# One layer of a hybrid diffusion trunk on one core: delta projections regrouped, experts chosen tile by tile, weight loads split over two stages

**Trace summary.** One profiled execution on the slowest core, in us unless ns is written; L12 is line 12 of the kernel. 1 busy time (PEld: TensorE's weight loads), 2 busy tenths in 40 slices (PEclk: granted clock), 3 DMA queues, 4 the chain that ended last, 5 costly groups with the idle time before them and its releaser, 6 DMA issues. The chain is left out here.

```text
span 3048.1 us, 47227 instructions
## 1 busy us (share of the span) xinstructions
PE 2760.5 (91%) x18415; PEld 1515.1 (50%) x18415; DVE 1294.7 (42%) x1842; ACT 637.8 (21%) x1150; POOL 552.3 (18%) x554
## 2 busy tenths in 40 slices
PE   4999979999998987879999999999759999999996
PEld 3544478899844445554444444445424444343342
DVE  2566655555466436660388321113422322232221
ACT  4222233333222136661000111002200000000000
POOL 0111145555311000000000000000012332232322
PEclk7999989999999999999999999999879999999998
DMA  6110000000001000003022223112356999968622
GB/s 231 28 28 28 0 8 1 1 1 1 22 21 48 0 14 0 0 0 76 25 80 73 73 73 117 31 29 85 133 231 212 396 341 376 398 248 328 219 81 74
DMA packets 187802, 314.78 MB, mean 103 GB/s; under 512 B 13264, under 2 KB 125287, under 8 KB 187335
## 3 DMA queue, kind: packets, MB, share of 16 engines
q1 hardware_dynamic: 172519, 289.53, 26.4%
q0 software_dynamic: 15168, 23.60, 3.5%
HBM read 295.13 MB, written 22.41 MB: 104 GB/s over the span
## 5 line engine op out<-in xcount | busy, mean ns | idle before, releaser
L2344 PE MATMUL p_gate_up<-w_unit,rowsT 128*32 128x512 f32 x4672 | 520.2, 596 | 30.0 <-DVE rowsT L2400 19.2
L1731 PE MATMUL p_gate<-hT,w_gate 128*128 128x512 f32 x768 | 342.0, 598 | 7.1 <-DVE region L1855 5.7
L2344 PEld LDWEIGHTS p_gate_up<-w_unit,rowsT 128*32 128x32 f32 x4672 | 153.5, 111 | 352.5 <-issue 302.5
L1002 PE MATMUL p_w<-hT,w_c 128*128 128x512 f32 (+1 forms) x704 | 264.0, 536 | 7.5 <-ACTq L219 7.5
L2358 PE MATMUL p_y<-w_unit,hiddenT 128*32 128x256 f32 x4672 | 265.6, 379 | 1.2 <-DVE hiddenT L2410 1.2
L1731 PEld LDWEIGHTS p_gate<-hT,w_gate 128*128 128x128 f32 x768 | 144.0, 191 | 183.0 <-issue 181.1
L2396 DVE STREAM_TRANSPOSE rows_turned<-rows 128x256 f32<-128x256 f32 x74 | 33.0, 446 | 457.6 <-PE p_gate_up L2344 450.7
L2358 PEld LDWEIGHTS p_y<-w_unit,hiddenT 128*32 128x32 f32 x4672 | 154.1, 110 | 130.1 <-issue 42.8
L1249 POOL TENSOR_TENSOR masked<-lt,const 128x512 f32<-128x512 f32 x140 | 175.9, 1272 | 144.9 <-PE p_a L1292 92.5
L1002 PEld LDWEIGHTS p_w<-hT,w_c 128*128 128x128 f32 x704 | 134.7, 191 | 133.9 <-issue 121.0
L2381 ACT ACTIVATE sigmoid<-p_gate_up 128x256 f32<-128x256 f32 x73 | 28.0, 383 | 789.0 <-PE p_gate_up L2344 789.0
(11 more groups left out here) (336 smaller groups left out, 3711.3 us busy)
## 6 DMA issues: line engine op xcount, KB each, us to landing
w_unit<-in_w_gate SPq DMA_DIRECT2D x128, 512.0 KB
w_unit<-in_w_up SPq DMA_DIRECT2D x128, 512.0 KB
w_unit<-in_w_down SPq DMA_DIRECT2D x128, 512.0 KB
w_b<-in_w_mod SPq DMA_DIRECT2D x32, 512.0 KB
w_gate<-in_w_in SPq DMA_DIRECT2D x24, 512.0 KB
region<-in_w_mod SPq DMA_DIRECT2D x4, 2048.0 KB
w_c<-in_w_in SPq DMA_DIRECT2D x16, 512.0 KB
w_branch<-in_w_branch SPq DMA_DIRECT2D x24, 256.0 KB
```

The source lines that it names most:

```text
L1002: last = nc.tensor.matmul(p_w[i % 4][:, 0:size], w[n][:, c, :], k.hT[:, c, at:at + size], start=(c == 0), stop=(c == KD - 1))
L1731: last = nc.tensor.matmul(p_g[half][:, :], wg[i][:, c, :], k.hT[:, c, CTX + at:CTX + at + 512], start=(c == 0), stop=(c == KD - 1))
L2344: last = nc.tensor.matmul(p_gu[part, :].rearrange("p (m c r) -> p m c r", m=2, r=BLK), xT[:, c, :], unit[:, :, j], start=(c == 0), stop=(c ...
```

**Old kernel.**

- median of 3 runs: 3049.96 us (3048.33 to 3051.09)
- the profiled execution: 3049.85 us
- its span, first to last instruction: 3048.1 us
- PE busy: 2760.5 us (91%)
- DVE, ACT, POOL busy: 1294.7, 637.8, 552.3 us
- moved by DMA: 314.78 MB, 103 GB/s in the mean

**Reference program.**

```
p_lat = modulate(x, norm1_w, sh1, sc1) @ w_in          # 1024 latent tokens, D = 1024
p_ctx = modulate(ctx, norm1_w, csh1, csc1) @ w_in[:, :CTX_COLS]   # 256 context tokens, a prefix
ya = diff_attn_branch(...); yb = conformer_conv(...); yc = gdn_branch(p_lat, p_ctx, ...)
x = x + g1 * merge_branches((ya, yb, yc), gates, w_branch, w_out)
h2 = modulate(x, norm2_w, sh2, sc2)
x = x + g2 * moe_ffn(h2, router_w, router_bias, w_gate, w_up, w_down)

def gdn_prepare(cols, conv_w, a_log, dt_bias):          # the delta branch's inputs, 4 heads
    q, k, v = split(silu(depthwise_conv(cols[..., :3 * C_WIDTH], conv_w)), 3)
    q = l2_normalize(q) * C_HEAD_DIM ** -0.5;  k = l2_normalize(k)
    beta = sigmoid(cols[..., o:o + 8])
    g = -exp(a_log) * softplus(cols[..., o + 8:] + dt_bias)
    return q, k, v, g, beta

def route(h, router_w, router_bias):
    scores = sigmoid(h @ router_w)                      # 16 experts in 4 groups of 4
    grp = (scores + router_bias).reshape(-1, 4, 4)
    best = argmax(top_k(grp, 2)[0].sum(-1))             # one group ...
    expert = best * 4 + top_k(grp[best], 2)             # ... and two experts in it
    w = scores[expert];  return expert, w / w.sum()
```

**Change tried.**

1. In `delta_in`, beta and decay come first, ahead of the loop over heads. Their weights are padded with zeros to 32 columns, and 4 channel groups are multiplied side by side into four groups of 32 partitions; a matmul with `pick` adds the four and turns the result. The end of the stage has nothing after the last head.
2. q is projected, convolved, normed and scaled for the latent tokens alone (10 chunks a head in place of 11); its sums of squares are two matmuls of 512 columns in place of three of 428. There are five banks in place of four; beta shares the bank of the sums.
3. In `project_out`, DVE chooses the experts of a tile in 20 steps (`choose`): those of the tile before between xn and h2T of a tile, and those of the last tile after the loop. `route` has no ranks left. The first tile stands ahead of the loop.
4. In `route`, the tables take 16 matmuls each in place of 64, into four partial tables, which ACT copies and one `pick` matmul adds. POOL gathers the first block's rows there, and DVE turns them there.
5. SP issues 9 units of weights in `route` and the other 11 at the start of `experts`.

```diff
@@ prepare: SP, DVE
+                sp.wait_ge(s("beta_padded"), 1)
+                sp.dma_start(k.w_beta[:, :, 0:16], dr["w_in"][0, :, C_BETA:C_BETA + 16]...
...
+                nc.vector.memset(k.w_beta[:, :, :], 0.0).then_inc(s("beta_padded"), 1)
@@ delta_in
-    SPANS = [(0, 428), (428, 428), (856, 428)]
+    PARTS = [CHUNKS[1:], CHUNKS, CHUNKS, CHUNKS[1:]]
+    FIRST = [0, 2, 5, 8, 10]
+    LO = [LAT, 0, 0]
+    SPANS = [[(LAT, 512), (LAT + 512, 512)], [(0, 428), (428, 428), (856, 428)]]
...
+                pe.wait_ge(s("beta_loaded"), 16)
+                for i, (at, size, _) in enumerate(CHUNKS):
+                    for c in range(KD // 4):
+                        for j in range(4):
+                            last = nc.tensor.matmul(p_w[i][32 * j:32 * j + 32, 0:size], w16[:, 4 * c + j, :],
+                                                    k.hT[:, 4 * c + j, at:at + size], start=(c == 0),
+                                                    stop=(c == KD // 4 - 1))
+                    last.then_inc(s("beta_rows"), 1)
+                for t in range(TOK // P):
+                    pe.wait_ge(s("beta_rows_stored"), 1 if t < 2 else 2 if t < 6 else 3)
+                    last = nc.tensor.matmul(p_b[:, 16 * t:16 * t + 16], bT[:, t * P:(t + 1) * P], k.c("pick")[:, 0:16],
+                                            start=True, stop=True)
+                last.then_inc(s("beta_projected"), 1)
                 with pe.Fori(0, HEADS) as it:
...
-                for i, (at, size, _) in enumerate(CHUNKS):
-                    for c in range(KD):
-                        last = nc.tensor.matmul(p_w[i][0:16, 0:size], w16[:, c, :], k.hT[:, c, at:at + size],
-                                                start=(c == 0), stop=(c == KD - 1))
-                    last.then_inc(s("beta_rows"), 1)
@@ project_out: DVE
+                def choose(ps, it):
+                    ps.after("logits")
...
+                    ch.run(V.tensor_tensor(biased[:, :], score, k.rows[:, 16:32], ALU.add))
+                    ch.run(V.tensor_tensor(pairs[:, :, :, :], b4.unsqueeze(3).to_broadcast([P, 4, 4, 4]),
+                                           b4.unsqueeze(2).to_broadcast([P, 4, 4, 4]), ALU.is_ge))
...
+                    ch.run(V.tensor_scalar(score, more[:, :], wsum[:, 0:1], None, ALU.mult))
...
+                    V.tensor_scalar(xn[:, :], x1[:, :], rinv[:, 0:1], None, ALU.mult).then_inc(s("xn"), 1)
+                    if not first:
+                        choose(ps.step(1), it + -1)
                     ps.after("turned")
...
+                tile(0, True)
+                with dve.Fori(1, SEQ // P) as it:
+                    ch.enter(it + -1, 2 + 20)
+                    tile(it, False)
+                ch.leave(SEQ // P - 1)
+                choose(Pass(s, dve, SEQ // P - 1, per), SEQ // P - 1)
@@ route
-                for u in range(UNITS):
+                for u in range(UNITS_AHEAD):
                     load_unit(k, sp, u)
...
-                        for j in range(4):
-                            last = nc.tensor.matmul(bank[BLK * j:BLK * j + BLK, 0:N_BLK], val[:, i, t, :],
-                                                    in_blk[:, i, t, :], start=(n == 0), stop=(n == 2 * NT - 1))
-                    last.then_inc(s("tables"), 1)
+                        i, t, j = n // NT, n % NT, n % 4
+                        last = nc.tensor.matmul(bank[BLK * j:BLK * j + BLK, 0:N_BLK], val[:, i, t, :], in_blk[:, i, t, :],
+                                                start=(n < 4), stop=(n >= 2 * NT - 4))
+                    last.then_inc(s("parts"), 1)
+                    pe.wait_ge(s("parts_stored"), m + 1)
+                    nc.tensor.matmul(p_sum[m][:, 0:N_BLK], k.c("pick"), part[:, :], start=True, stop=True) \
+                        .then_inc(s("tables"), 1)
...
+                pool.wait_ge(s("rows_known"), 1)
+                nc.gpsimd.tensor_copy(k.row_x[:, :], k.block_row[:, 0:1]).then_inc(k.exp_signals("row_x"), 1)
+                pool.wait_ge(k.exp_signals("row_x"), 1)
+                gather_rows(k, pool)
...
+                turn_rows(k, dve, ch, 0)
@@ experts
+                for u in range(UNITS_AHEAD, UNITS):
+                    load_unit(k, sp, u)
...
-                gather(0)
...
-                turn_x(0)
```

More of the change, by code:

```diff
@@ L65 @@
 CONST["spare"] = CONST["token"] + SEQ // P
-CONST_W = CONST["spare"] + 1
+CONST["later"] = CONST["spare"] + 1
+CONST["second"] = CONST["later"] + 16
+CONST["first"] = CONST["second"] + 4
+CONST_W = CONST["first"] + 4
 def constant_table():
@@ L102, in constant_table @@
     t[:, CONST["token"]:CONST["token"] + SEQ // P] = i[:, None] + P * np.arange(SEQ // P) - SEQ
+    four = np.arange(4)
+    t[:, CONST["later"]:CONST["later"] + 16] = (four[:, None] < four[None, :]).reshape(1, 16)
+    t[:, CONST["second"]:CONST["second"] + 4] = four - 1
+    t[:, CONST["first"]:CONST["first"] + 4] = four - 2
     t[:, CONST["spare"]] = 4 * (SEQ + i % BLK) + i // BLK
@@ L963, in delta_in @@
         ea = k.sb(st, "exp_a_log", [P, 8])
[L964 removed]
+        p_w = [k.ps(st, f"p_w{i}", [P, 512]) for i in range(5)]
         p_s = k.ps(st, "p_sum", [P, 1536])
[L966 removed]
+        p_b = p_s[:, 0:160]
         def before(ps, name, n):
@@ L981, in _ @@
                     src = [w_in_tile(dr, it * P + C_Q + BW * n) for n in range(4)]
-                    for n, last in enumerate((2, 5, 8, 10)):
+                    for n, last in enumerate((1, 4, 7, 9)):
                         ps.after_last("projected", last)
@@ L1036, in _ @@
                 credit(s, act, per, "raw", "z_sigmoid", "sigmoid", "squared", "rooted")
+                for i, (at, size, _) in enumerate(CHUNKS):
+                    act.wait_ge(s("beta_rows"), i + 1)
+                    nc.scalar.activation(bT[:, at:at + size], p_w[i][:, 0:size], ACT.Copy) \
+                        .then_inc(s("beta_rows_stored"), 1)
+                act.wait_ge(s("beta_projected"), 1)
+                nc.scalar.activation(k.beta[:, :, :], p_b.rearrange("p (t n) -> p t n", t=10)[:, :, 0:8],
+                                     ACT.Sigmoid).then_inc(s("beta_done"), 1)
+                act.wait_ge(s("decay_in"), 1)
+                nc.scalar.activation(zb[:, :, :], zb[:, :, :], ACT.Exp).then_inc(s("decay_exp"), 1)
+                nc.scalar.activation(ea[:, :], k.rows[:, 0:8], ACT.Exp).then_inc(s("decay_exp"), 1)
+                act.wait_ge(s("decay_exp"), 2)
+                nc.scalar.activation(zb[:, :, :], zb[:, :, :], ACT.Ln, bias=1.0).then_inc(s("decay_ln"), 1)
                 with act.Fori(0, HEADS) as it:
@@ L1073, in _ @@
                     for i in range(2):
-                        ps.after("projected", 9 + i)
+                        ps.after("projected", FIRST[3] + i)
                         ps.after_last("z_done", i)
-                        nc.scalar.activation(k.zsig[:, i, :], p_w[(9 + i) % 4][:, :], ACT.Sigmoid) \
+                        nc.scalar.activation(k.zsig[:, i, :], p_w[(FIRST[3] + i) % 5][:, :], ACT.Sigmoid) \
                             .then_inc(s("z_sigmoid"), 1)
@@ L1939, in project_out @@
         rinv = k.sb(st, "inverse", [P, 1])
+        biased = k.sb(st, "biased", [P, N_EXP])
+        pairs = k.sb(st, "pairs", [P, 4, 4, 4])
+        less = k.sb(st, "less", [P, N_EXP])
+        more = k.sb(st, "more", [P, N_EXP])
+        pair_g = k.sb(st, "group_pairs", [P, 4, 4])
+        less_g = k.sb(st, "group_less", [P, 4])
+        more_g = k.sb(st, "group_more", [P, 4])
+        gsum = k.sb(st, "group_sum", [P, 4])
+        wsum = k.sb(st, "weight_sum", [P, 1])
         p_o = k.ps(st, "p_out", [P, D])
@@ L2049, in _, with tile @@
+                def tile(it, first):
                     ps = Pass(s, dve, it, per)
@@ L2111, in route @@
         p_wt = k.ps(st, "p_block_weights", [P, 512])
+        p_sum = [k.ps(st, f"p_table{i}", [P, 512]) for i in range(2)]
         with nc.Block() as block:
```

270 lines of the change are left out of this document (127 added, 143 removed).

**Estimate beforehand.** PE was taken to pace the heads, a serial tail to end `delta_in`, and SP's issues then the gather to end `route`. 15.7 − 6.3 + 12.9 + 20.5 = 42.8 off 3049.85 gave 3007.0 us, range 3000 to 3023.

**After the run.** The edit saved 1.5% of the run time.

The change takes 3004.09 us (median of 4 runs, 2999.85 to 3006.47) where the kernel before takes 3050.21 (4 runs): a ratio of 0.9848, 95% interval 0.9831 to 0.9865. That is 46.1 us less between medians; 42.8 were forecast, with a range of 3000 to 3023. The profiled execution of the change has a span of 3004.7, 43.4 less than before.

What follows compares the result with a forecast made beforehand.

Steps and rivals of the forecast that it cites:

- heads: In delta_in, dropping q's chunk of 256 and shortening its sums saves 15.7 us over four heads, bounds 13.8 to 16.7.
- beta first: At the start of delta_in, beta's matmuls partly at half clock delay the heads: 6.3 us lost, 11.6 if half throughout.
- end of `delta_in`: After the last sums only the last scaling and a barrier stay, 13.3 of 26.2 us: 12.9 saved.
- choosing: In project_out, 20 steps take 4.4 us a tile, hidden except at the last tile: route starts 6.85 us later.
- `route`, start to first gate: From route's start, chain, gather, turn and barrier take 24.2 us; 20.5 saved with choosing paid.
- rest: Splitting units nine and eleven, larger constants, beta's padding, the fifth bank and the peeled first tile change nothing.
- choosing is hidden in the inner tiles: In project_out, against the rival that all tiles pay for choosing: 28.5 us more, 3035.5; chance 0.03.
- nine units are not too few: Against the rival that experts' first blocks wait for loads, losing route's gain: 3034.4 us; chance 0.05.
- PE holds the heads: In delta_in, against the rival that DVE or POOL set the heads' pace: 3022.7 us; chance 0.04.
- The gather was not dearer than forecast: Against the rival that the gather waits behind nine units or the clock stays low: 3012 to 3020 us; chance 0.06.
- The chain of `route`: In route, count, tables, copy, pick matmul and steps to in_block take 14.0 us, 14.2 with POOL's start.
- the low end of 3.7: In route, the gather was put at 7.56 us, at lowest 3.7, an x row block's time with little beside it.

Runs made afterwards that it cites:

- choose twice: The changed kernel with choose's twenty steps run a second time, into scratch, between xn and h2T in tiles 1 to 7: 3023.93 us.
- q's context chunk: The changed kernel with q's chunk of 256 context tokens put back, 11 chunks a head and q's sums in three of 428: 3027.38 us.
- the warmed one: The changed kernel with five throw-away matmuls of 128x512 at the end of prepare, before beta: 3002.02 us.
- split alone: The kernel before with only the units changed, 9 issued in route and 11 at the start of experts: 3040.3 us, ratio to before 0.9966.
- beta at the end: The changed kernel with beta and decay after the heads again, beside the last head's scaling, softplus without the split by sign: 2999.87 us.
- both ends: The changed kernel with beta beside the last head's scaling, and project_out's last tile with choose behind h2T and an early sigmoid table: 2994.77 us.
- the four-unit run: The changed kernel with 4 units issued in route and 16 at the start of experts: 3007.57 us.

**Why the prediction was right, step by step.**

| step | forecast | measured |
|---|---|---|
| heads | 15.7 saved | 16.4: four times 71.72 − 67.61 |
| beta first | 6.3 lost | 8.2: the last sums end 8.6 earlier, 0.4 of it from the stage's start |
| end of `delta_in` | 12.9 saved | 13.2 |
| choosing | 6.85 lost | 7.0: last tile 2.36, its choose and wait 4.66 |
| `route`, start to first gate | 24.2 long | 23.8 |
| rest | 0 | saved: 0.9 in `experts`, 0.4 ahead of `delta_in`, 0.6 ahead of `project_out`; lost: 0.8 in `delta` |

The mechanism was right in each place, and the rivals fell: choosing is hidden in the inner tiles and has an end to its cover (choose twice), nine units are not too few (PE waits for no load in the first two blocks), and PE holds the heads (q's context chunk). The gather was not dearer than forecast, and beta only by 1.9. That the sum comes within 0.6 us of the profiled difference is in part luck: beta's 1.9 is made up by 0.7 in the heads and by the rest, of which `experts` alone scatters by 7 us between profiles. The profiled execution, 3006.47, is the slowest of the change's four; the median's further 2.7 us lie within their scatter of 6.6, and no row tells them.

Of **choosing** the step cost was the row's: 20 steps in 4.48. The Trainium skill, "VectorE: DVE Perf Modes", section "The TRN2 errata — SBUF-src ops pay a fixed extra latency per instruction", speaks against small steps; the trace bears out the price and not the loss, since in six of its eight places nobody waited. What these 160 steps replace in `route` are 54 steps of 8 to 128 columns in the trace, not 63.

**Beta** was the term mis-sized, by 1.9 of 6.3, in two places. First, "the granted clock was 0.51 until 76" was read from one execution and carried over. Eight profiles with beta first, all with the same list there (the warmed one aside), give 6.2 to 7.4 us for its matmuls where the full clock takes 4.5, and with heads first the loss was 1.5 and 1.7 (before, split alone) or 2.3 and 2.8 (beta at the end, both ends). The length of that stretch scatters from run to run; what sets it, no run here settles. The Trainium skill, "TensorE: Matmul & The Clock Gate", in the section on the HAM clock gate, says that the point of the rise varies between runs of one kernel; the profiles, of kernels with the same list there, agree. Second, "the last `pick` matmuls 0.9" has room for the eight instructions that need ACT's last store, and left out that the other twelve stand ahead of them in PE's queue, behind all of beta: the store is hidden beside those, and the 20 take 2.25 to the first head, where store and picks were put at 1.8.

**Heads**: the wait before the sums shrank from 1.85 to 1.63, since q's square is shorter (1.05 where it was 1.26); it was bounded, but taken as unchanged.

**The chain of `route`** came out 0.4 short by errors that nearly cancel. Shorter were the count (0.92 and not 1.46), the pick matmul with ACT's copy (1.1 and not 1.8) and the gather (by 0.2); longer were the table with its wait (1.6 and not 1.2), the steps up to in_block (by 0.2) and the barrier with PE's start (1.7 and not 1.06).

**The gather's** 7.38 was right for the reason given, and the four-unit run shows that reason: with no other loads beside it it takes 3.94, which the low end of 3.7 foresaw.

**What to carry to other kernels.**

Where two engines end a stage, an edit to either alone buys only the distance to the other: ask for each what the end would be with the other gone. Work on an engine off the path is free up to the slack of its own place in the loop and no further, and the last pass has another slack than the inner ones, so it may want another order. A number that a throttle sets, read in one execution, is one draw: take it from several stretches, or give it a range.

**What the runs showed of the hardware.**

A gather of 128 rows took 7.38 us while DMA moved 420 GB/s beside it, and 3.94 with nothing else moving. Of SP's 40 issues in `route` before, the first fourteen took 0.33 to 0.71 us each and the later ones 1.03 to 2.72, so a long list of loads holds its issuer, and the barrier behind it. Throw-away matmuls at the end of `prepare` had the clock at its full level before the next stage began. Where PE paused for 1.50 us behind them, the next matmuls still ran at the full clock, and the window from 80 to 82 us shows 0.78; where it paused for 1.87 us, the window from 74 to 76 us shows 0.50. What made the clock fall in each, no run shows.
